# The last quarter of the MLP's down projection as seven half-size products, added corner by corner

## The edit

Segment 3 makes its down product as the seven products, too. The fourth and fifth of the seven change places in every segment (with their operands' buffers and the load that the swap releases). The seven sums of segments 0 to 2 are still joined into corners during the up slabs of segment 3. Then each product of segment 3 is added from PSUM straight into the corners that it belongs to, and the normalisation and the residual of tokens 0 to 255 are done before the sixth and seventh product are added, those of tokens 256 to 511 after them. GpSimd's loop over the segments, which issues the loads that add one quarter of the weights to another, now takes in segment 3, ahead of the load of the last gain. The diff, cut to its core:

```diff
         for g in range(SEGMENTS):
             for u in range(4 * g, 4 * g + 4):
                 slab(("up", u), square_slab(rows("mlp_w1"), u * SW, (u + 1) * SW))
-            if g < SEGMENTS - 1:
-                for i in range(FORMS):
-                    slab(("form", g, i), [])
-        for n in range(2):
-            for kk in range(2):
-                row_slab(("down", n, kk), rows("mlp_w2"), n, kk, 8 * (SEGMENTS - 1))
+            for i in range(FORMS):
+                slab(("form", g, i), [])
...
-        for g in range(SEGMENTS - 1):
-            for i, place in enumerate((spareRaw[0], upRaw[0], spareRaw[0], spareRaw[2], upRaw[1], spareRaw[1], upRaw[1])):
+            for i, place in enumerate((spareRaw[0], upRaw[0], spareRaw[0], upRaw[1], spareRaw[2], spareRaw[1], upRaw[1])):
                 raw_place[slab_at["form", g, i]] = place
...
-            FORM_ACT = (0, 1, 3, 6, 4, 5, 2)
+            FORM_ACT = (0, 1, 3, 4, 6, 5, 2)
...
-                if q == 3 and t == 1:
+                if q == 3 and (t == 1 or g == SEGMENTS - 1 and i == FORMS - 1):
                     mm.then_inc(product_ready, 1)
...
-                if g == SEGMENTS - 1:
-                    continue
                 for i, pairs in ((0, range(3)), (1, range(2)), (0, range(3, 4)), (1, range(2, 4))):
...
-            for kk in range(2):
-                for t in range(NT):
-                    down_tile(0, kk, t)
-            for t, kk in ((0, 0), (1, 0), (0, 1), (1, 1), (2, 0), (2, 1), (3, 0), (3, 1)):
-                down_tile(1, kk, t)
...
         @block.scalar
+            def corner_square(n, t, count):
+                act.wait_ge(form_taken, SUMMED + count)
+                row_square(2, n, t, corner(n, t))
...
                 for i in range(FORMS):
                     high(slab_at["form", g, i] + 2)
-                    if g == 0:
+                    if g == 0 or last and i == 0:
                         ready(("form", g, i))
-                        copy(sums[i][:, :, :], form_pair(g, i)).then_inc(form_copied, 1)
+                        if last:
+                            act.wait_ge(sums_joined, 2)
+                        copy(sums[3 if last else i][:, :, :], form_pair(g, i)).then_inc(form_copied, 1)
+                    if last and i == 1:
+                        for t in range(2):
+                            corner_square(0, t, 2)
+            for t in range(2):
+                corner_square(1, t, 5)
+            for t in range(2):
+                row_root(2, t)
+            for t in range(2, NT):
+                corner_square(1, t, 6)
+            for t in range(2, NT):
+                corner_square(0, t, 5 + t)
+                row_root(2, t)
...
         @block.vector
+            def last_form(i):
+                low(slab_at["form", SEGMENTS - 1, i] + 2)
+                dve.wait_ge(product_ready, ready_at["form", SEGMENTS - 1, i])
+            def add_form(i, k, op=ALU.add):
+                d = sums[k][:, :, :]
+                return V.tensor_tensor(d, d, form_pair(SEGMENTS - 1, i), op)
+            def scale_last(t):
+                V.tensor_tensor(scaled[:, t, :], corner(1, t), gainPost[2][:, T:], ALU.mult).then_inc(last_scaled, 1)
...
+            dve.wait_ge(sums_joined, 7)
+            last_form(0)
+            dve.wait_ge(form_copied, FORMS + 1)
+            add_form(0, 1).then_inc(form_taken, 1)
+            last_form(1)
+            dve.wait_ge(form_taken, SUMMED + 1)
+            add_form(1, 1).then_inc(form_taken, 1)
+            last_form(2)
+            link(add_form(2, 4))
+            add_form(2, 5).then_inc(form_taken, 1)
             dve.wait_ge(gains3_loaded, 16)
+            for t in range(2):
+                dve.wait_ge(row_squared[2], t + 1)
+                V.tensor_tensor(corner(0, t), corner(0, t), gainPost[2][:, 0:T], ALU.mult).then_inc(first_scaled, 1)
+            last_form(3)
+            dve.wait_ge(form_taken, SUMMED + 3)
+            u = sums[3][:, :, :]
+            V.tensor_tensor(u, form_pair(SEGMENTS - 1, 3), u, ALU.subtract).then_inc(form_taken, 1)
+            dve.wait_ge(form_taken, SUMMED + 4)
+            for k, op in ((4, ALU.add), (5, ALU.add), (6, ALU.subtract)):
+                d = sums[k][:, :, :]
+                link(V.tensor_tensor(d, d, u, op))
+            last_form(4)
+            add_form(4, 4, ALU.subtract).then_inc(form_taken, 1)
+            dve.wait_ge(form_taken, SUMMED + 5)
+            for t in range(2):
+                scale_last(t)
+            for t in range(2):
+                row_sum(2, t)
             dve.wait_ge(x3_loaded, 16)
+            for t in range(2):
+                row_inverted(t)
+                last_half(t)
+                first_half(t)
+            last_form(5)
+            link(add_form(5, 6, ALU.subtract))
+            add_form(5, 5).then_inc(form_taken, 1)
+            dve.wait_ge(form_taken, SUMMED + 6)
+            for t in range(2, NT):
+                scale_last(t)
+            def last_corner(t):
+                dve.wait_ge(product_ready, ready_at["form", SEGMENTS - 1, FORMS - 1] + t - 3)
+                V.tensor_tensor(corner(0, t), form_pair(SEGMENTS - 1, FORMS - 1)[:, t - 2, :], corner(0, t), ALU.add).then_inc(form_taken, 1)
+                dve.wait_ge(form_taken, SUMMED + 5 + t)
+                V.tensor_tensor(sums[2][:, t - 2, :], corner(0, t), gainPost[2][:, 0:T], ALU.mult).then_inc(first_scaled, 1)
+            last_corner(2)
+            row_sum(2, 2)
+            row_inverted(2)
+            last_half(2)
+            last_corner(3)
+            first_half(2)
+            row_sum(2, 3)
+            row_inverted(3)
+            last_half(3)
+            first_half(3)
...
         @block.gpsimd
-            for g in range(SEGMENTS - 1):
+            for g in range(SEGMENTS):
                 pool.wait_ge(quarter_loaded[1], 16 * (g + 1))
                 add_quarter(spareRaw[1], g, 1, 1, quarter_added[1])
...
-                pool.wait_ge(low_ready, split_at[slab_at["form", g, 4]])
+                pool.wait_ge(low_ready, split_at[slab_at["form", g, 3]])
                 add_quarter(upRaw[1], g, 1, 0, quarter_added[2])
             pool.wait_ge(product_ready, ready_at["up", 15])
             load_gain(gainPost[2], 6, gains3_loaded)
```

More of the change, by code:

```diff
@@ L178, in layer @@
         formL = at("up_forms_low", [P, 7, 4, 2 * P], 124, F32R)
-        h1H = at("up_high", [P, KD, T], 96, F32R)
-        h1L = at("up_low", [P, KD, T], 124, F32R)
         h1 = at("up", [P, 2, 2, T], 152)
@@ L365, in layer @@
                 raw_place[slab_at["up", u]] = upRaw[u % 2]
-        for g in range(SEGMENTS - 1):
-            for i, place in enumerate((spareRaw[0], upRaw[0], spareRaw[0], spareRaw[2], upRaw[1], spareRaw[1], upRaw[1])):
+            for i, place in enumerate((spareRaw[0], upRaw[0], spareRaw[0], upRaw[1], spareRaw[2], spareRaw[1], upRaw[1])):
                 raw_place[slab_at["form", g, i]] = place
-        for i, place in enumerate((*spareRaw, upRaw[0])):
-            raw_place[slab_at["down", i // 2, i % 2]] = place
         halved = {slab_at[name] for name in slab_at if name[0] in ("cw", "ck", "cv")}
@@ L377, in layer @@
                                               ("up", 0), ("up", 1), ("up", 4), ("up", 8), ("up", 12))}
-        halved |= {slab_at["form", g, i] for g in range(SEGMENTS - 1) for i in range(FORMS)}
+        halved |= {slab_at["form", g, i] for g in range(SEGMENTS) for i in range(FORMS)}
         pieces_of = {s: 2 if s in halved else 1 for s in range(SLABS)}
@@ L382, in layer @@
                                                         ("bp", 1, 3), ("nq", 0), ("kk", 0), ("vv", 0))})
-        pieces_of.update({slab_at["form", g, 2]: 4 for g in range(SEGMENTS - 1)})
+        pieces_of.update({slab_at["form", g, 2]: 4 for g in range(SEGMENTS)})
         split_at = [sum(pieces_of[i] for i in range(s + 1)) for s in range(SLABS)]
@@ L510, in layer @@
                 product(("up", u), "A", slab_at["up", u])
[L511 to L515, removed]
-        for t in range(NT):
[L517 to L521, removed]
+            for i in range(FORMS):
+                if g == SEGMENTS - 1 and i == FORMS - 1:
+                    part(None)
+                part(slab_at["form", g, i])
+                ready_at["form", g, i] = events[0]
         held = {slab_at["co", 0, 0]: 0, slab_at["co", 1, 1]: 1}
@@ L546, in corner @@
         def corner(n, t):
-            return sums[((1, 3), (6, 5))[t // 2][n]][:, t % 2, :]
+            return sums[((1, 4), (6, 5))[t // 2][n]][:, t % 2, :]
         def row_rank(name, n, t):
+            if name == ("down",):
+                return t + (2 if t < 2 else 4)
             return 4 * (t // 2) + 2 * n + t % 2 if name == ("co",) else NT * n + t
@@ L679, in layer @@
                 source_ready[slab_at["up", u]] = (up_loaded[u % 2], 16 * (3 * g + u % 4 // 2 + 1))
-        for g in range(SEGMENTS - 1):
+        for g in range(SEGMENTS):
```

(69 more changed lines are left out.)

## The computation

```python
D_MODEL, SEQ = 1024, 512
D_FF = 4 * D_MODEL
    # ... the attention branches, the merge and the cross-attention come first
    h = rmsnorm(x, g[NORM_PRE_MLP])
    x = x + rmsnorm(jnp.square(jax.nn.relu(h @ mlp_w1[l])) @ mlp_w2[l], g[NORM_POST_MLP])
```

## Baseline

| | us |
|---|---|
| median of 3 runs | 1434.55 |
| the profiled execution | 1434.28 |
| its span in the profile | 1432.5 |
| TensorE busy | 1421.0 (99%) |
| VectorE busy | 771.7 (54%) |
| ScalarE busy | 617.5 (43%) |
| up slabs of segment 2 end, seven products begin | 1300.44 |
| up slabs of segment 3 end, direct down product begins | 1382.36 |

### One profiled run, no edit

One profiled execution on the slowest core, in us unless ns is written; L12 is line 12 of the kernel. 1 busy time (PEld: TensorE's weight loads), 2 busy tenths in 40 slices (PEclk: granted clock), 3 DMA queues, 4 the chain that ended last, 5 costly groups with the idle time before them and its releaser, 6 DMA issues.

```text
span 1432.5 us, 17397 instructions
## 1 busy us (share of the span) xinstructions
PE 1421.0 (99%) x7066; PEld 1156.6 (81%) x7066; DVE 771.7 (54%) x1326; ACT 617.5 (43%) x1013; POOL 82.8 (6%) x69
## 2 busy tenths in 40 slices
PE   9999999999999999999999999999999999999998
PEld 8867778887888888886777788887779888888886
DVE  6577857855243364465355244573355645656545
ACT  4455541225234343355346324453343654535342
POOL 0000000022120001000000110000000101001000
PEclk9999999999999999999999999999999999999999
DMA  6210223222322244541110424253123995768511
GB/s 202 64 46 32 74 89 117 89 88 75 102 65 82 70 145 150 176 132 45 31 59 30 162 88 147 90 176 103 59 89 127 244 239 139 197 172 184 168 74 59
DMA packets 127938, 160.42 MB, mean 112 GB/s; under 512 B 7365, under 2 KB 98754, under 8 KB 127603
## 3 DMA queue, kind: packets, MB, share of 16 engines
q1 hardware_dynamic: 117088, 133.51, 29.0%
q0 software_dynamic: 10624, 25.73, 8.3%
q10 hardware_dynamic: 146, 0.07, 0.0%
HBM read 155.06 MB, written 4.24 MB: 111 GB/s over the span
## 4 chain that ended last, share of the span: by engine, by line
PE 98%; DVE 1%; ACT 1%; issue 0%; DMA 0%; DVEq 0%; ACTq 0%
PE dense L809 24%; PE dense L811 24%; PE dense L810 24%; PE score L955 4%; PE score L972 3%; PE turned L972 3%; PE turned L955 2%; PE turned L965 1%; PE score L965 1%; PE score L809 1%; PE score L811 1%; PE score L810 1%; PE turned L811 1%; PE turned L809 1%; PE turned L810 1%; PE score L1126 1%
## 5 line engine op out<-in xcount | busy, mean ns | idle before, releaser
L809 PE MATMUL dense<-hidden_high,weight_high 128*128 128x512 f32 (+1 forms) x840 | 327.1, 389 | 0.0
L811 PE MATMUL dense<-hidden_high,weight_low 128*128 128x512 f32 (+1 forms) x840 | 320.7, 382 | 0.0
L810 PE MATMUL dense<-hidden_low,weight_high 128*128 128x512 f32 (+1 forms) x840 | 320.4, 381 | 0.0
L1495 ACT ACTIVATE weight_high<-raw 128x1024 fp32r<-128x1024 f32 (+5 forms) x178 | 211.9, 1227 | 218.5 <-PE dense L811 194.0
L2014 DVE TENSOR_TENSOR weight_low<-raw,weight_high 128x2048 fp32r<-128x2048 f32 (+2 forms) x78 | 158.9, 2046 | 192.5 <-ACT weight_high L1495 192.4
L811 PEld LDWEIGHTS dense<-hidden_high,weight_low 128*128 128x128 f32 x840 | 157.9, 188 | 30.8
L810 PEld LDWEIGHTS dense<-hidden_low,weight_high 128*128 128x128 f32 x840 | 158.2, 188 | 29.2 <-issue 0.5
L809 PEld LDWEIGHTS dense<-hidden_high,weight_high 128*128 128x128 f32 x840 | 158.1, 188 | 29.0 <-issue 0.5
L2009 DVE TENSOR_TENSOR weight_low<-raw,weight_high 128x1024 fp32r<-128x1024 f32 (+1 forms) x98 | 104.3, 1113 | 91.6 <-ACT weight_high L1495 91.6
L809 PE MATMUL dense<-weight_high,hidden_high 128*128 128x256 f32 (+1 forms) x288 | 82.0, 285 | 0.1
L811 PE MATMUL dense<-weight_high,hidden_low 128*128 128x256 f32 (+1 forms) x288 | 81.2, 282 | 0.0
(11 more groups left out here) (379 smaller groups left out, 2501.0 us busy)
## 6 DMA issues: line engine op xcount, KB each, us to landing
raw<-in_w_in SPq DMA_DIRECT2D x33, 1024.0 KB, 5.3
raw<-in_mlp_w SPq DMA_DIRECT2D x23, 1024.0 KB, 5.6
raw<-in_w_branch SPq DMA_DIRECT2D x12, 1024.0 KB, 5.3
down_raw<-in_mlp_w SPq DMA_DIRECT2D x12, 1024.0 KB, 6.1
raw<-in_mlp_w POOLq DMA_DIRECT2D x9, 1024.0 KB, 8.6
raw<-in_nsa_cmp_w SPq DMA_DIRECT2D x8, 1024.0 KB, 5.4
raw<-in_cross_wkv SPq DMA_DIRECT2D x8, 1024.0 KB, 5.2
down_raw<-in_mlp_w POOLq DMA_DIRECT2D x6, 1024.0 KB, 12.1
```

The source lines that it names most:

```text
L809: pe.matmul(out_ap, ah, bh, start=first, stop=False)
L810: pe.matmul(out_ap, ah, bl, start=False, stop=False)
L811: return pe.matmul(out_ap, al, bh, start=False, stop=last)
L1495: return nc.scalar.activation(dst, src, ACT.Copy, scale=scale)
```

## Forecast, written ahead of the run

The prediction took TensorE to bound the kernel before and VectorE's chain to set the end after; 3.6 us of serial work and 2 us for the gain, 5.6 us, turn 1434.55 into 1440.2 us, range 1437.0 to 1442.5.

## Timing with the edit

Change in run time: +0.49%.

The changed kernel took 1441.49 us (median of 5 runs, 1441.03 to 1442.27) against 1434.54 us: 7.0 us slower, a ratio of 1.0049 with a 95% interval of 1.0034 to 1.0064. Its profiled execution took 1441.64 us with a span of 1439.8 us.

The account below looks back on a forecast made before the run.

Parts of the forecast that it names:

- TensorE gives up 5.4 us and it doesn't matter: Segment 3: 24 of 192 matmuls go, 5.4 us; TensorE finishes some 38 us after the up slabs, but the end hangs on VectorE.
- standing about 1 us for the seventh product's weights: Segment 3: TensorE was to wait about 1 us for these weights, off the path.
- The work in series costs 3.6 us: End of segment 3: VectorE's unbroken run ends near 51.3 us after the up slabs, against 47.7 before, so 3.6 us more.
- these squarings: Segment 3: two squarings on ScalarE, counted among the work that put the fourth split's end near 21 us.
- The gain comes 2 us too late: Segment 3: the gain's load stands behind the last adding load; VectorE wants it at 23.7 us and waits 2 us.
- landing near 26 us into the stage: Segment 3: the gain lands near 26 us, behind an adding load issued near 15 us that lands after 8.6 us.
- the sum: Segment 3: 3.6 us of VectorE's series and 2 us of waiting for the gain make 5.6 us, all on VectorE's chain.

## Afterwards

### Why the prediction was right

The prediction said 1440.2 us, slower; the changed kernel took 1441.5, against 1434.5 before. The main cause is the one it named: the end hangs on VectorE and no longer on TensorE. Work of VectorE, with ScalarE's between, that stands in series makes the last stage 3.2 us longer, and two loads that come late to that series add 3.7 us. The "last stage" is the time from the start of ScalarE's operation on the last up slab to the end of the span: 48.31 us before, 55.16 after. An "adding load" is one by which GpSimd adds a quarter of the weights to another. The points, one by one:

- **TensorE gives up 5.4 us and it doesn't matter: right.** The step was that the end would hang on VectorE. The trace shows VectorE busy 9.86 and 9.55 us of 10 in the two stretches from 1410 to 1430 us of the span, and its last operation ends 12 us after the last matmul. With 16 of the last product's 24 matmuls left out, the last stage took 55.24 us instead of 55.16: no gain at all. With the two late loads mended it took 51.48 us, and with three of VectorE's adds (3.74 us) left out besides, 48.26, so 3.22 us less. The prediction had TensorE standing about 1 us for the seventh product's weights; it stood 1.6 us, and 2.2 us for the sixth's, off the path all the same.
- **The work in series costs 3.6 us: right, 3.2 measured.** With both loads out of the way VectorE waits for no transfer, TensorE only 0.3 us, and the last stage is still 51.48 us against 48.31 before. This is the largest single part of the measured slowdown. The direct product gave VectorE one add for each finished tile, with the tile's normalisation beside the next tile's matmuls. The seven products give it wide adds of 1.2 us into several corners each, and the first tile can only be finished after the fifth product. All of that, and three weight splits of 2.36 us, stand in one program behind one another. Not all of it is VectorE busy: it still stands 2.35 us for ScalarE, which squares two tiles before it rounds the fifth product's weights. At the same place of segment 2, where no tile is squared in between, that stop was 1.55 us and VectorE's split began 0.9 us sooner. The prediction counted these squarings in; what another order on ScalarE would bring was not tried.
- **The gain comes 2 us too late: right in kind, in part by luck in size.** Its load was issued after the last adding load, on GpSimd's queue, and landed 9.15 us later; VectorE stood 1.99 us for it. When the gain was loaded ahead of that load the wait was gone. But the prediction's landing near 26 us into the stage does not follow from its own figures, 15 us and 8.6 us, which make 23.6; for the other 2.4 us it gave no reason. In the changed kernel the adding load was issued 17.2 us in, held up by the late weights of the next point, and the gain landed 27.1 us in. With those weights in time (the residual loaded later) the adding load was issued 15.5 us in and took 8.2, the gain landed 1.3 us behind it, 24.9 us in, and VectorE stood 1.54 us.
- **What the sum lacked.** First, the 2 MB load of the residual rows, issued at the end of the up slabs, now meets an adding load that brings the fourth product's weights. That one took 15.67 us, and ScalarE stood 1.84 us. With the residual's load put off until the weights had landed, the adding load took 9.9 us, the stop was gone, the last stage 2.05 us shorter and the time 1439.8 us. Second, 0.5 us was lost ahead of segment 3, in segment 0, where the swap of the fourth and fifth product makes a split that waits for an adding load one product earlier: ScalarE waited 2.71 us for those weights there, and segment 0's seven products with the next segment's first up slab took 47.78 us instead of 47.30. In the profiled executions of seven kernels with this swap that stretch took 47.29 to 48.46 us, longer by what ScalarE's stop exceeded some 2.2 us. The swap alone, in the kernel before, took 1434.68 us, with an interval that holds 1, so its cost rests on the traces and is not shown by the time.

In the last stage: 3.2 us of work in series and 3.7 us of the two waits make the 6.85 us by which it grew. By the profiled executions the kernel grew by 7.3 us where the prediction had 5.6: the residual's load (1.7 us) and the loss in segment 0 (0.5) were missing from the sum, and the work in series was put 0.4 too high. The gain and the residual are two loads that were harmless before, when no adding load ran behind the up slabs. The Trainium skill says of this, in "DMA: Bandwidth & Descriptors", section "Issuing engines are not separate DMA queues", that transfers started by different engines run on the same 16 DMA engines and interleave. The trace agrees: the residual was issued by SyncE and the adding load by GpSimd, and the latter took 15.67 us beside the residual, 9.9 us with the residual put off.

What stays open is why the adding loads vary so from one execution to the next. In kernels with the same code up to there, ScalarE's stop for the fourth product's weights was 1.84, 2.14 and 3.31 us in segment 3 beside the residual's load, and from 1.84 to 3.39 us in segment 0. How the spread of the changed kernel's own runs, 1441.0 to 1442.3, divides between the two is not shown, as only one of them was profiled.

### What to carry to other kernels

An algorithm with fewer products pays only as long as the engine that adds them up has the time: before taking matmuls out of a kernel's last stage, add up in order all that the other engines must do from the first product to the store, and see whether that is still shorter. Work that leaves tile by tile has a short tail; products that are spread over several results put off the first finished tile. And when work moves to a stage that had idle transfer queues, look at the small loads that sat there: they were timed for an empty queue.

### What the runs showed of the hardware

An adding load of 1 MB took 15.7 us, and 16.4 and 17.0 us in two other kernels, when a 2 MB load was issued 2 us behind it from another engine's queue; with the 2 MB load put off the same load took 9.9 us. That later load held up the earlier one. A gain of 512 KB took 9.15 us when it was issued 0.75 us behind an adding load on the same queue, and 4.0 us when it was issued ahead of one with little else under way.
